# Hybrid decoder layer on one core: eight sums for the first gate/up round from VectorE to GpSimd, with a reordered attention, early weight units and a split last gain

## What was changed

1. In MLA, PE's list alone: the third of the four value tiles goes ahead of the pair's first scores (after the wait for the rotary work, `r_done`), the fourth stays between the two scores; the next pair's queries are made one block earlier each. The last pair has no next queries.
2. The transposes of x1's first half go ahead of panels 21 and 23 instead of 20 and 22, and ACT's copies follow panels 20 and 22.
3. The first two weight units of round 0 (tiles 2 and 3 of form 0, which now come first) are split during panels 26 and 27 into buffers of their own (`early_hi`, `early_lo`), and the weight sum of that half follows panel 29. One more weight quarter is loaded early in place of another. The rest of DVE's and ACT's list around the last panels is arranged for it.
4. The eight sums of x's forms go from DVE's list to the end of GpSimd's, in the order S3_0, S1_0, S2_0, S3_1, S1_1, S4_0, S2_1, S4_1. S4 also waits for the lo part of form 5.
5. In the tail one of the two last gain products moves ahead of the last row sum.

```diff
@@ gpsimd
+            def x_sum_of(which):
...
+                if which in (S3_0, S3_1):
+                    pool.wait_ge(x_scaled, 16 + 8 * j + 8)
+                    last = nc.gpsimd.tensor_tensor(s3, a11, a21, ALU.subtract)
+                elif which in (S1_0, S1_1):
+                    pool.wait_ge(x_sum, which - 1)
+                    last = nc.gpsimd.tensor_tensor(a21, a21, a22, ALU.add)
+                elif which in (S2_0, S2_1):
+                    pool.wait_ge(x_sum, (S3_0, S3_1)[j])
+                    last = nc.gpsimd.tensor_tensor(s2, a22, s3, ALU.subtract)
+                else:
+                    pool.wait_ge(x_sum, (S2_0, S2_1)[j])
+                    pool.wait_ge(x_lo, 2)
+                    last = nc.gpsimd.tensor_tensor(a12, a12, s2, ALU.subtract)
+                last.then_inc(x_sum, 1)
+
+            for which in range(S3_0, S4_1 + 1):
+                x_sum_of(which)
@@ scalar
-                if i in (19, 21):
-                    x_copies(0, i // 2 - 9)
+                if i in (20, 22):
+                    x_copies(0, i // 2 - 10)
                 if i in (22, 23):
                     x_form_hi((0, 5)[i - 22])
+                if i in (26, 27):
+                    split_early_hi(i - 26)
...
-                if u >= 3:
+                if u >= 5:
                     act.wait_ge(u_done, u - 2)
@@ vector
+                if i in (26, 27):
+                    split_unit_lo(0, 0, i - 24)
+                if i == 29:
+                    weight_sum(0, 1, 1)
...
-            first_units(0, 0, 2)
-            weight_sum(0, 1, 0)
             mix_take(1, 2, 0)
             mix_take(1, 2, 1)
-            group_rstd(2, 3, 15, 5, 2, lambda: mix_take(1, 3, 0))
+
+            def last_takes():
+                mix_take(1, 3, 0)
+                mix_take(1, 3, 1)
+
+            group_rstd(2, 3, 15, 5, 2, last_takes)
             residual(2)
...
-            group_rstd(3, 4, 16, 6, 3, last_take)
+            group_rstd(3, 4, 16, 6, 3, lambda: first_units(0, 0, 1))
             residual(3)
-            first_units(0, 3, 4)
+            first_units(0, 1, 2)
             first_units(1, 0, 2)
-            x_sum_of(S3_0)
-            x_sum_of(S1_0)
             first_units(1, 2, 3)
             x_form_lo(1, 0)
-            weight_sum(0, 1, 1)
+            weight_sum(0, 1, 0)
             first_units(1, 3, 4)
-            x_sum_of(S2_0)
-            x_sum_of(S3_1)
-            x_sum_of(S1_1)
             first_units(2, 0, 1)
             x_form_lo(1, 1)
             first_units(2, 1, 2)
             weight_sum(0, 2, 0)
-            x_sum_of(S4_0)
             first_units(2, 2, 3)
-            x_sum_of(S2_1)
             x_form_lo(2, 0)
             first_units(2, 3, 4)
-            x_sum_of(S4_1)
             weight_sum(0, 2, 1)
...
+            late_gains(3, 4, (0,))
             row_add(3, 1)
-            y_rstd(3, 4, squared(3, 1, 1), 10, 6, 16, lambda: late_gains(3, 4, (0, 1)))
+            y_rstd(3, 4, squared(3, 1, 1), 10, 6, 16, lambda: late_gains(3, 4, (1,)))
@@ tensor
                 values_of(p, 0, bank[2])
+                values_of(p, 1, bank[2])
+                pe.wait_ge(r_done, p + 2)
+                values_of(p, 2, bank[7])
                 scores(2 * p)
-                pe.wait_ge(r_done, p + 2)
-                values_of(p, 1, bank[7])
+                values_of(p, 3, bank[7])
                 scores(2 * p + 1)
                 transposes(2 * p)
...
                 values(2 * p)
+                if p < PAIRS - 1:
+                    queries(p + 1, 0)
                 transposes(2 * p + 1)
                 if p < PAIRS - 1:
-                    queries(p + 1, 0)
+                    queries(p + 1, 1)
...
-                values(2 * p + 1)
-                if p < PAIRS - 1:
-                    queries(p + 1, 1)
...
-                if i in (20, 22):
-                    x1_transposes(0, i // 2 - 10)
+                if i in (21, 23):
+                    x1_transposes(0, (i - 21) // 2)
                 out_products(i)
```

More of the change, by code:

```diff
@@ L630, in unit_no, with v_order, unit_place, t1_count @@
         def unit_no(b, f_, v):
-            return 28 * b + 4 * order(b).index(f_) + v
+            return 28 * b + 4 * order(b).index(f_) + v_order(b, f_).index(v)
+        def v_order(b, f_):
+            return (2, 3, 0, 1) if (b, f_) == (0, 0) else (0, 1, 2, 3)
+        def unit_place(u):
+            if u < 2:
+                return early_hi[u], early_lo[u]
+            return unit_hi[u % 3], unit_lo[u % 3]
+        def t1_count(b, half):
+            return (2, 1)[half] if b == 0 else 8 * b + half + 1
         def product_bank(b, f_):
@@ L726, in w_place @@
             def w_place(b, what, half):
-                if (b, what, half) == (0, "b12", 0):
+                if (b, what, half) == (0, "b12", 1):
                     return w_early
@@ L1831, in x_form_lo, with split_unit_lo, weight_sum @@
                 nc.vector.tensor_tensor(dst, raw_form, hi, ALU.subtract).then_inc(x_lo, 1)
+            def split_unit_lo(b, f_, v):
+                u = unit_no(b, f_, v)
+                dve.wait_ge(u_hi, u + 1)
+                hi, lo = unit_place(u)
+                nc.vector.tensor_tensor(lo[:, :, :], unit_source(b, f_, v), f(hi[:, :, :]),
+                                        ALU.subtract).then_inc(u_lo, 1)
+            def weight_sum(b, form, half):
+                s1, s2, s3 = (w_slot[slot][half][:, :, :] for slot in slots(b))
+                t1 = w_early[:, :, :] if (b, half) == (0, 1) else s2
+                if form == 1:
+                    dve.wait_ge(*loaded(b, "b11", half))
+                    dve.wait_ge(*loaded(b, "b12", half))
+                    nc.vector.tensor_tensor(t1, t1, s1, ALU.subtract).then_inc(g_sum, 1)
+                elif form == 2:
+                    dve.wait_ge(*loaded(b, "b22", half))
+                    dve.wait_ge(u_lo, unit_no(b, 1, 2 * half + 1) + 1)
+                    dve.wait_ge(g_sum, t1_count(b, half))
+                    if (b, half) == (0, 0):
+                        dve.wait_ge(used, Q_FFN)
+                    nc.vector.tensor_tensor(s2, s3, t1, ALU.subtract).then_inc(g_sum, 1)
+                elif form == 3:
+                    dve.wait_ge(g_sum, 8 * b + half + 3)
+                    dve.wait_ge(u_lo, unit_no(b, 0, 2 * half + 1) + 1)
+                    nc.vector.tensor_tensor(s1, s2, s1, ALU.subtract).then_inc(g_sum, 1)
+                else:
+                    dve.wait_ge(*loaded(b, "b21", half))
+                    dve.wait_ge(g_sum, 8 * b + half + 5)
+                    dve.wait_ge(u_lo, unit_no(b, 2, 2 * half + 1) + 1)
+                    nc.vector.tensor_tensor(s2, s1, s2, ALU.subtract).then_inc(g_sum, 1)
             mix_lo(1)
@@ L2379, in keys_of, with values_of @@
                 last.then_inc(m_proj, 1)
-            def values_of(p, half, b):
+            def values_of(p, t, b):
                 hi, lo = k4(whi[(Q_MLA + 1) % 2]), k4(wlo[(Q_MLA + 1) % 2])
[L2384 to L2390, removed]
+                dst = b[:, 256 * (t % 2):256 * (t % 2) + 256].rearrange("p (h n) -> p h n", h=2)
+                for k in range(KL):
+                    v = [w[:, k, :].rearrange("p (h n) -> p h n", h=2)[:, :, P:256] for w in (hi, lo)]
+                    last = three(dst, [ckv[i][:, k, P * t:P * t + P] for i in range(2)], v, k == 0, k == KL - 1)
+                if t % 2:
+                    last.then_inc((m_proj, used)[t // 2], 1)
             def scores(h):
@@ L2524, in g_unit @@
                 n, u = 7 * b + order(b).index(f_), unit_no(b, f_, v)
-                if v == 0 and n >= 4:
+                at = v_order(b, f_).index(v)
+                if at == 0 and n >= 4:
                     fb, bb = (n - 4) % 7, (n - 4) // 7
@@ L2547, in g_unit @@
                         a = [xf(f_, h, kk, t) for h in range(2)]
-                        w = [r[u % 3][:, k, :] for r in (unit_hi, unit_lo)]
-                        nc.tensor.matmul(dst, a[0], w[0], start=kk == 0, stop=False)
+                        w = [r[:, k, :] for r in unit_place(u)]
+                        nc.tensor.matmul(dst, a[0], w[0], start=(at, k) == (0, 0), stop=False)
                         nc.tensor.matmul(dst, a[0], w[1], start=False, stop=False)
-                        last = nc.tensor.matmul(dst, a[1], w[0], start=False, stop=kk == 7)
+                        last = nc.tensor.matmul(dst, a[1], w[0], start=False, stop=(at, k) == (3, 1))
                 last.then_inc(u_done, 1)
@@ L2565, in _ @@
                 for f_ in order(b):
-                    for v in range(4):
+                    for v in v_order(b, f_):
                         g_unit(b, f_, v)
-                        if b == 0 and (f_, v) == (0, 2):
+                        if b == 0 and (f_, v) == (0, 0):
                             x1_transposes(1, 0)
```

91 lines of the change are left out of this document (29 added, 62 removed).

## The program it belongs to

```python
h = rms_norm(x, g_mix_pre);  proj = h @ w_in                  # 2048 -> 2368
c_q, c_kv, k_r, sq, sk, sv = split(proj)
q  = rms_norm(c_q) @ w_uq   (8 heads: 128 plain + 64 rotary)
kv = rms_norm(c_kv) @ w_ukv (8 heads: 128 key + 128 value), k_r rotary, shared
out_a = causal softmax attention(q, k, v)                      # MLA, 8 heads
out_b = 128-window attention with sinks and T5 bias(sq, sk, sv) # 16 heads, 2 kv heads
mix = concat(out_a, out_b) @ w_o
x1  = x + rms_norm(mix, g_mix_post)
h   = rms_norm(x1, g_ffn_pre)
ff  = (silu(h @ w_gate) * (h @ w_up)) @ w_down                # 2048 -> 5632 -> 2048
y   = x1 + rms_norm(ff, g_ffn_post)
```

## Where the time went without the edit

| | |
|---|---|
| median of three runs | 1928.44 us |
| the profiled execution | 1928.04 us, its span 1926.2 us |
| PE busy | 1885.4 us (98%) |
| PEld busy | 1560.3 us (81%) |
| DVE busy | 1515.5 us (79%) |
| ACT busy | 915.9 us (48%) |
| POOL busy | 53.4 us (3%), 41 instructions |
| chain that ended last | PE 61%, DVE 3%, issue 1%, DMA 1% |

### Profiler output for the unedited kernel

The page is one execution under the profiler, slowest core; times in us unless marked ns, Lnnn a source line. Parts: engine busy times, 40 slices in busy tenths (PEclk is TensorE's granted clock), DMA queues, the critical chain, the costliest instruction groups (busy, mean ns, idle before and its releaser), DMA issues.

```text
span 1926.2 us, 22133 instructions
## 1 busy us (share of the span) xinstructions
PE 1885.4 (98%) x8730; PEld 1560.3 (81%) x8730; DVE 1515.5 (79%) x1606; ACT 915.9 (48%) x1220; POOL 53.4 (3%) x41
## 2 busy tenths in 40 slices
PE   8999999999999999999999999999999999999998
PEld 6888788888887778888888888888888788888886
DVE  5763486676456988888988889888888888888888
ACT  6331394455464744554545545545455733333332
POOL 1210040000000000000000000000000000000000
PEclk9999999999999999999999999999999999999999
DMA  8434201116665344272452633725436866547563
GB/s 244 116 97 113 83 23 61 61 66 240 240 240 168 117 153 156 96 251 93 159 195 84 224 121 131 235 83 185 154 110 228 307 250 241 202 164 268 213 226 129
DMA packets 205251, 314.28 MB, mean 163 GB/s; under 512 B 7555, under 2 KB 142812, under 8 KB 199260
## 3 DMA queue, kind: packets, MB, share of 16 engines
q1 hardware_dynamic: 202112, 306.21, 46.3%
q10 hardware_dynamic: 3036, 6.66, 1.1%
HBM read 263.01 MB, written 52.98 MB: 164 GB/s over the span
## 4 chain that ended last, share of the span: by engine, by line
PE 61%; DVE 3%; issue 1%; DMA 1%; ACT 0%; DVEq 0%; ACTq 0%
PE pair L2549 13%; PE pair L2551 13%; PE pair L2550 13%; PE pair L2598 6%; PE pair L2599 6%; PE pair L2600 6%; PE pair L2560 1%; PE pair L2619 1%; PE pair L2617 1%; PE pair L2618 1%; DVE unit_lo L1852 1%; DMA w_b<-in_w_down 1%; DVE ring_lo L2079 0%; DVE xf_lo L1831 0%; DVE w2a L1877 0%
## 5 line engine op out<-in xcount | busy, mean ns | idle before, releaser
L2549 PE MATMUL pair<-unit_hi,xf_hi 128*128 128x512 f32 x1232 | 485.6, 394 | 8.0 <-DVE unit_lo L1852 8.0
L2551 PE MATMUL pair<-unit_hi,xf_lo 128*128 128x512 f32 x1232 | 480.6, 390 | 0.0
L2550 PE MATMUL pair<-unit_lo,xf_hi 128*128 128x512 f32 x1232 | 480.3, 390 | 0.0
L2549 PEld LDWEIGHTS pair<-unit_hi,xf_hi 128*128 128x128 f32 x1232 | 231.6, 188 | 58.5 <-issue 7.0
L2551 PEld LDWEIGHTS pair<-unit_hi,xf_lo 128*128 128x128 f32 x1232 | 231.7, 188 | 49.3
L2550 PEld LDWEIGHTS pair<-unit_lo,xf_hi 128*128 128x128 f32 x1232 | 231.9, 188 | 46.8
L457 DVE TENSOR_TENSOR wlo<-raw,whi 128x2048 fp32r<-128x2048 f32 (+2 forms) x62 | 131.0, 2118 | 97.4 <-ACT whi L450 97.3
L450 ACT ACTIVATE whi<-raw 128x2048 fp32r<-128x2048 f32 (+2 forms) x62 | 109.7, 1775 | 166.8 <-PE pair L696 158.2
L2598 PE MATMUL pair<-ring_hi,hfs 128*128 128x512 f32 x480 | 187.4, 390 | 1.5 <-ACT ht L1286 0.8
L2599 PE MATMUL pair<-ring_lo,hfs 128*128 128x512 f32 x480 | 186.8, 389 | 0.0
L2600 PE MATMUL pair<-ring_hi,hfs 128*128 128x512 f32 x480 | 186.8, 389 | 0.0
(11 more groups left out here) (369 smaller groups left out, 3392.8 us busy)
## 6 DMA issues: line engine op xcount, KB each, us to landing
w_b<-in_w_down SPq DMA_DIRECT2D x40, 1024.0 KB, 5.1
h_forms<-h_stage SPq DMA_DIRECT2D x71, 512.0 KB, 5.0
raw<-in_w_o SPq DMA_DIRECT2D x32, 1024.0 KB, 5.0
hfs<-h_forms SPq DMA_DIRECT2D x30, 1024.0 KB, 8.3
raw<-in_w_in SPq DMA_DIRECT2D x18, 1024.0 KB, 5.7
w1a<-in_w_gate SPq DMA_DIRECT2D x16, 512.0 KB, 3.6
w1a<-in_w_up SPq DMA_DIRECT2D x16, 512.0 KB, 5.5
w1b<-in_w_gate SPq DMA_DIRECT2D x16, 512.0 KB, 3.7
```

The costliest lines, as they stand in the source:

```text
L2549: nc.tensor.matmul(dst, a[0], w[0], start=kk == 0, stop=False)
L2550: nc.tensor.matmul(dst, a[0], w[1], start=False, stop=False)
L2551: last = nc.tensor.matmul(dst, a[1], w[0], start=False, stop=kk == 7)
```

## A guess before measuring

DVE sets the pace in the first gate/up round and PE follows; elsewhere DVE has room. 1928.04 - 1.4 - 1.3 - 0.6 + 6.3 = 1931.0, plus 0.4 for the median, gave 1931.4 us, range 1924.5 to 1935.8.

## Measured

New time over old: 1.0016, so close to no change.

The changed kernel takes 1932.48 us, median of 17 runs (1930.4 to 1934.45), against 1928.9 for the kernel before, also 17 runs. The ratio is 1.0016, 95% interval 1.0010 to 1.0023: 3.6 us slower, just under the 0.2% of the prediction. The profiled execution has a span of 1930.4 us, 4.2 more than before.

What follows compares the result with a forecast made beforehand.

Steps and rivals of the forecast that it cites:

- MLA, -1.4: PE's waits in MLA for rotary queries and second transposes shrink: -1.4 us, bounds -3.4 and +0.4.
- x1's transposes, -1.3: Two PE waits of 1.5 us in all at x1's transposes are covered by one more panel: -1.3 us.
- Early units, no cost, first sum 0.5 earlier: Early unit work fits DVE's waits in the last panels; the first sum starts at 625.9, from 626.37.
- The sums, +6.3: First gate/up round: DVE reaches `w2a` 9.7 us later with 3.4 less ahead, and PE pays nearly whole: +6.3 us.
- The exclusion: POOL's sums and DVE's two-input SBUF instructions take turns, each POOL turn being lost to DVE: 2.05 us a sum.
- a sign that it is wrong: First round: the prediction is wrong if DVE's weight sum `w2a` starts before 648 or after 655; about 651 expected.
- The other sign: First round: the prediction is wrong if DVE's subtractions stay at 1.2 us while POOL works.
- Tail, -0.6: At the kernel's end, with one last gain product left after the root, the end comes 0.6 us earlier; bound 0.
- No exclusion: Rival, chance 0.08: POOL reads beside DVE, the 9.1 us leave DVE for nothing, time 1922.6 us.
- Sums in DVE's gaps: Rival, chance 0.15: POOL's sums made while DVE waits for forms cost no turn; three of seven hidden give 1925.3 us.
- A slower TensorE: Rival, chance 0.19: new PE waits ahead of units 7 to 10 drop its clock; three drops lose 2.9, giving 1934.3 us.

Runs made afterwards that it cites:

- the run without early units: The kernel before with MLA's order, x1's transposes a panel later and the split last gain; sums on VectorE, no early weight units: 1923.14 us.
- memsets: The changed kernel with each of GpSimd's eight sums replaced by a memset of the same destination: 1918.07 us.
- copies: The changed kernel with each of GpSimd's eight sums replaced by a copy of one operand to the same destination: 1921.94 us.
- the run with two sums: The changed kernel with six sums on VectorE and only the first two (S3 and S1 of the first half) on GpSimd: 1926.14 us.
- the kernel with the sums back: The changed kernel with the eight sums of x's forms back on VectorE, all else stays changed: 1922.29 us.
- the sums alone: The kernel before with only the move of the eight sums to GpSimd: 1938.65 us.
- three sums on POOL: The changed kernel with five sums on VectorE and only the last three on GpSimd: 1925.47 us.
- MLA as before: The changed kernel with PE's list in MLA undone to the earlier order, all else stays changed: 1935.14 us.

## Looking back

### Why the prediction was right, and where its sizes were off

The range held 1932.48, the sign and the mechanism were the forecast's, and the forecast of 1931.4 was 1.1 low. That it came so close is in part luck: by the stages MLA won 1.65 more than forecast and the sums cost 1.3 more, the tail won 0.3 less, and these errors cancel. By its steps:

- **MLA, -1.4.** It was -3.05. No single step carries the difference. In the second pair the scores start 3.08 us ahead of the rotary product before (346.18 to 349.26) and 1.94 now, so 1.1 was won where the row had a wait of 0.65: the wait that it names leaves out the small gaps inside the scores, which the text had named and not counted in full. 0.7 of it comes back ahead of the first transposes, as forecast, of which 0.54 stands there as a wait. That leaves 0.4 in this pair, close to the 0.35 taken; in the first and third pair only 0.44 comes back, and 0.6 and 0.7 are left. The second transposes gave 0.4 in each pair, not 0.26 (the gap by starts is longer than the wait of the row here as well). In all, 1.2 is won in the first and third pair, 0.9 in the second, and the last pair lost 0.2, not 0.4. PE's rows of the second pair, before (the first) and after (the others):

```profile
346.18 0.28 PE L694 MATMUL pair<-kn_hi,qn_hi 128*128 128x256 f32 x1
```

```profile
347.82 0.28 PE L710 MATMUL pair<-kn_hi,qn_hi 128*128 128x256 f32 x1
349.76 0.28 PE L2436 MATMUL pair<-kr_hi,qr 128*128 128x256 f32 x1
356.41 1.42 PE L2450 MATMUL pair<-ident,mp 128*128 128x128 f32 x11 [0.54 <-DVE mp L1770]
```

- **x1's transposes, -1.3.** -1.30 by the stage. No run undid it alone, but the eight profiles with it, the run without early units among them, have 183.05 to 183.13 us for the out-projection, and the two without it 184.35.
- **Early units, no cost, first sum 0.5 earlier.** Counted from the round's first unit, the first sum starts 0.56 earlier. Right.
- **The sums, +6.3.** +7.6 for the round, in which the early units win some 0.6, so about 8 for the sums alone. The exclusion and the one-for-one turns were as the earlier trace rows showed them, and the runs with memsets, copies and sums confirm them. The turn was mis-sized: 2.05 was taken between 1.92 and 2.2, and it is 2.2, the upper bound, which had given +7.4. The group mean of 1.92 is of an operand that is a broadcast, and the doubled 1.10 was the nearer row. One count was off too: `w2a` starts 8.9 us later counted from the first unit, not 9.7, since the eighth sum runs beside `w2a` and stretches it to 4.31 in place of 2.29. In the profile's own clock `w2a` starts at 647.52, before 648, which the prediction had named as a sign that it is wrong. By that sign as written it failed: it had left out that the whole round starts 3.0 earlier, as its own gains in MLA and the out-projection demand. The other sign, subtractions that stay at 1.2, did not appear. PE's waits for weight units came to 12.2, not 14, and four subtractions are stretched to 3.3 or 3.4, not eight, since the first sums run while DVE waits and the last one runs beside `w2a`.
- **Tail, -0.6.** From the last matmul to the last row operation of DVE it is 0.60 shorter (4.32 to 3.72); of that, 0.3 is left at the end of the span. No run undid it alone. From the last matmul to the end the eight profiles with the moved product have 9.34 to 9.70 us, the two without it 9.95 and 10.28.
- **The rivals.** *No exclusion* fell. *Sums in DVE's gaps* was half true: the second and third sum do run while DVE waits 3.36 us, but it waits for them, and the run with two sums shows that such a gap costs PE as much as turns do. *A slower TensorE* was seen and cost nothing against before. The clock fell three times, as that rival had it: after the wait of 4.1 the granted clock is 0.50, 1.2 GHz, in 640 to 643; after a wait of 2.62 it is 0.58 in 653 to 656; and it is 0.53 in 695 to 698. In the first two places DVE sets the pace: from 631.88 to 698.4 its list runs without a wait, and PE waits for it again, 2.3 us, ahead of the unit at 693.17. The third drop is the one that the kernel before has in 690 to 693.

The change as a whole is four parts that together win 6.6 us (1922.3 against 1928.9) and one that gives back 10.2. Both numbers hold the 1.0 of the slow clock near the end of the round, which the kernel with the sums back doesn't have and the other two have.

### What to carry to other kernels

An operation moved to an idle engine isn't free if it holds up a busy one, as POOL's reads of SBUF here held up DVE's instructions with two inputs: look in the trace for one place where both worked at once, and read how long the busy engine's next instruction took against the same row alone. Price the move as the helper's turn minus the saved instruction (here 2.2 - 1.14 for each sum), and ask of operations that fill a gap of the busy engine what will wait for the slower helper. Of several bounds for a cost take the one whose operands are the most like the new ones.

### What the hardware showed that was not expected

POOL's copy of one 128x1024 tile takes 1.04 us, a sum of two 2.40, a memset 0.95; only the memset leaves DVE alone. With both queues full (634.09 to 649.68 in the changed kernel), turns went strictly one for one, with no engine getting two in a row.

TensorE's clock near the end of the round isn't the same in all kernels. After the same wait of 2.3 us the granted clock fell to its lower level, 1.2 GHz (means of 0.50 to 0.74 in stretches of 3 or 4 us), in the kernel before, the changed one, and those with the sums alone, memsets, copies, three sums on POOL and MLA as before, and stayed at 1.00 with the sums back, with two sums and with no early units. The way from that unit to the first transposes takes 9.73 to 9.95 us in the seven (9.94 in the kernel before) and 8.96 to 9.00 in the three, so 0.7 to 1.0 us hangs on it. What decides it the runs don't show.
